# A decoder layer in f32: the first normalised x turned by a product with a diagonal matrix, and its squares split over two engines

### What is the reference?

```python
def rmsnorm(x, g):
    y = x * lax.rsqrt(jnp.mean(x * x, axis=-1, keepdims=True) + EPS)
    return y * g

h = rmsnorm(x, norm_mix)                 # the part that the change touches
proj = h @ w_in                          # [256, 1024] @ [1024, 2824]
qa, ka, va, qb, kb, vb, ob, ib, fb = jnp.split(proj, IN_SPLITS, axis=-1)
mix = concatenate([swa_sink_attention(qa, ka, va, ...), mlstm_chunkwise(...)])
x = x + mix @ w_out
x = x + cross_attention(rmsnorm(x, norm_cross), rmsnorm(mem, norm_mem), w_cq, w_ck, w_cv) @ w_co
hz = rmsnorm(x, norm_moe)
for e in range(N_EXPERTS):               # 32 experts, 6 MB of weights each
    he = jax.nn.silu(hz @ w_exp_gate[e]) * (hz @ w_exp_up[e])
    y = y + comb[:, e:e + 1] * (he @ w_exp_down[e])
return rmsnorm(x + y, norm_final)
```

### What does the change do?

The square sum of tile 0 is split: VectorE takes columns 0 to 511, ScalarE columns 512 to 1023, and the mean is put together by one instruction with the epsilon. The tiles are no longer scaled. VectorE instead writes the identity scaled by the tile's roots, a 128x128 diagonal matrix, into a part of `u` that is free then, and TensorE multiplies each 128x128 piece of the unscaled x by it, which gives the same bank contents as before: the piece turned and scaled. These are ordinary f32 matmuls in place of transposes. On VectorE the second mean and the second diagonal matrix now stand ahead of the copy of the gains to `vecs`.

```diff
+        roots_of_x = [u_f[:, 1024 * (t + 1) - P:1024 * (t + 1)] for t in range(NT)]
@@ ScalarE
+            act.wait_ge(s_x[0], 16)
+            did(nc.scalar.activation(xn[:, 0, 512:1024], x_sb[:, 0, 512:1024], ACT.Square, scale=D ** -0.5, accum_out=ss[:, 1:2]), s_sq1)
             act.wait_ge(s_x[1], 16)
-            did(nc.scalar.activation(xn[:, 1, :], x_sb[:, 1, :], ACT.Square, scale=D ** -0.5, accum_out=ss[:, 2:3]), s_sq1)
-            act.wait_ge(s_root, 2)
-            did(nc.scalar.activation(xn[:, 1, :], x_sb[:, 1, :], ACT.Copy, scale=rs[:, 1:2]), s_xn1)
+            did(nc.scalar.activation(xn[:, 1, 0:1024], x_sb[:, 1, :], ACT.Square, scale=D ** -0.5, accum_out=ss[:, 2:3]), s_sq1)
@@ TensorE
             for t in range(NT):
-                pe.wait_ge(s_xn1 if t else s_xn, 1)
+                pe.wait_ge(s_xn, t + 1)
                 for half in range(2):
-                    transposes(f"xT{t}{'ab'[half]}", [xn[:, t, (4 * half + k) * P:(4 * half + k + 1) * P] for k in range(4)])
+                    b = open_job(f"xT{t}{'ab'[half]}")
+                    for i in range(4):
+                        k = 4 * half + i
+                        mm = nc.tensor.matmul(b[:, i * P:(i + 1) * P], x_sb[:, t, k * P:(k + 1) * P], roots_of_x[t], start=True, stop=True)
+                    close_job(f"xT{t}{'ab'[half]}", mm)
@@ VectorE
             dve.wait_ge(s_x[0], 16)
-            did(V.tensor_tensor_reduce(xn[:, 0, :], x_sb[:, 0, :], x_sb[:, 0, :], 1.0 / D, 0.0, ALU.mult, ALU.add, ss[:, 0:1]))
+            did(V.tensor_tensor_reduce(xn[:, 0, 0:512], x_sb[:, 0, 0:512], x_sb[:, 0, 0:512], 1.0 / D, 0.0, ALU.mult, ALU.add, ss[:, 0:1]))
             settle()
-            did(V.tensor_scalar(ms[:, 0:1], ss[:, 0:1], EPS, None, ALU.add), s_mean)
+            dve.wait_ge(s_sq1, 1)
+            did(V.scalar_tensor_tensor(ms[:, 0:1], ss[:, 0:1], EPS, ss[:, 1:2], ALU.add, ALU.add), s_mean)
+            dve.wait_ge(s_ident, 16)
             dve.wait_ge(s_root, 1)
-            did(V.tensor_scalar(xn[:, 0, :], x_sb[:, 0, :], rs[:, 0:1], None, ALU.mult), s_xn)
-            dve.wait_ge(s_sq1, 1)
+            did(V.tensor_scalar(roots_of_x[0], ident, rs[:, 0:1], None, ALU.mult), s_xn)
+            dve.wait_ge(s_sq1, 2)
             did(V.tensor_scalar(ms[:, 1:2], ss[:, 2:3], EPS, None, ALU.add), s_mean)
+            dve.wait_ge(s_root, 2)
+            did(V.tensor_scalar(roots_of_x[1], ident, rs[:, 1:2], None, ALU.mult), s_xn)
             b = filled(dve, "rows")
             did(V.tensor_copy(vecs, b[:, 0:R_ALL]), freed("rows", "dve"))
             settle()
```

More of the change, by code:

```diff
@@ L315, in hymba_layer @@
         s_out = sem("s_out")
-        s_sq1, s_xn1 = sem("s_sq1"), sem("s_xn1")
+        s_sq1 = sem("s_sq1")
         s_filled = [sem(f"s_filled{i}") for i in range(8)]
```

### What does the profiler show before the change?

The page is one execution under the profiler, slowest core; times in us unless marked ns, Lnnn a source line. Parts: engine busy times, 40 slices in busy tenths (PEclk is TensorE's granted clock), DMA queues, the critical chain, the costliest instruction groups (busy, mean ns, idle before and its releaser), DMA issues.

```text
span 706.4 us, 8945 instructions
## 1 busy us (share of the span) xinstructions
PE 580.7 (82%) x3735; PEld 355.4 (50%) x3735; DVE 222.3 (31%) x538; ACT 89.9 (13%) x201; POOL 7.9 (1%) x19
## 2 busy tenths in 40 slices
PE   5999999999999999996864957649576595965985
PEld 5875568888998885441431413314142241423422
DVE  2367347858646563121201102011120101201011
ACT  2122213101022031110100001000010000101012
POOL 0000000000000000000000000000000000000000
PEclk9999999999999999997988889788897887988899
DMA  8999251410954798999999999999999999999993
GB/s 299 384 389 237 67 178 62 156 70 1 351 220 161 340 393 319 431 427 430 425 427 427 430 428 425 428 426 427 430 429 428 428 426 428 427 427 425 420 405 139
DMA packets 39789, 239.61 MB, mean 339 GB/s; under 512 B 4815, under 2 KB 7236, under 8 KB 26820
## 3 DMA queue, kind: packets, MB, share of 16 engines
q1 hardware_dynamic: 38316, 237.51, 82.5%
q10 hardware_dynamic: 1432, 1.51, 1.1%
HBM read 237.76 MB, written 1.25 MB: 338 GB/s over the span
## 4 chain that ended last, share of the span: by engine, by line
PE 59%; DMA 34%; SPq 3%; DVE 2%; issue 1%; ACT 0%; POOL 0%; POOLq 0%; DVEq 0%; ACTq 0%
DMA arena<-in_w_exp_up_dram 21%; DMA ring<-in_w_exp_up_dram 11%; PE bank L726 11%; PE bank L1589 9%; PE bank L1359 8%; PE bank L707 5%; PE bank L784 4%; PE bank L1373 4%; PE bank L762 4%; PE bank L1585 4%; SPq L494 3%; PE bank L1433 2%; PE bank L1347 2%; DMA arena<-in_w_exp_down_dram 2%; PE bank L1642 1%; PE bank L1622 1%
## 5 line engine op out<-in xcount | busy, mean ns | idle before, releaser
L726 PE MATMUL bank<-ring,arena 128*32 128x512 f32 x608 | 138.7, 692 | 53.3 <-DMA arena<-in_w_exp_up_dram 35.7
L726 PE MATMUL bank<-arena 128*32 128x512 f32 x416 | 122.6, 718 | 51.9 <-DMA ring<-in_w_exp_up_dram 36.7
L1039 DVE TENSOR_TENSOR arena<-bank,arena 128x256 f32<-128x256 f32 x32 | 13.6, 425 | 310.0 <-PE bank L707 310.0
L726 PEld LDWEIGHTS bank<-ring,arena 128*32 128x32 f32 x608 | 34.4, 125 | 97.3 <-issue 97.3
L726 PEld LDWEIGHTS bank<-arena 128*32 128x32 f32 x416 | 29.9, 129 | 106.3 <-issue 103.8
L707 PEld LDWEIGHTS bank<-arena 128*128 128x128 f32 x512 | 58.5, 192 | 14.1 <-issue 13.4
L707 PE MATMUL bank<-arena 128*128 128x64 f32 x512 | 61.0, 277 | 0.0
L762 PE MATMUL bank<-arena 128*128 128x512 f32 x128 | 57.8, 594 | 1.3 <-ACT arena L646 1.3
L1359 PE MATMUL bank<-arena,ring 128*128 128x256 f32 x256 | 56.5, 379 | 0.0
L1359 PEld LDWEIGHTS bank<-arena,ring 128*128 128x128 f32 x256 | 48.2, 190 | 7.4 <-issue 1.1
L1589 PE MATMUL bank<-ring,arena 128*128 128x256 f32 x192 | 42.9, 380 | 0.2 <-DVE arena L1991 0.2
(11 more groups left out here) (228 smaller groups left out, 539.1 us busy)
## 6 DMA issues: line engine op xcount, KB each, us to landing
ring<-in_w_exp_up_dram SPq DMA_DIRECT2D x17, 2048.0 KB, 37.9
ring<-in_w_exp_gate_dram SPq DMA_DIRECT2D x15, 2048.0 KB, 34.3
arena<-in_w_exp_gate_dram SPq DMA_DIRECT2D x13, 2048.0 KB, 35.1
ring<-in_w_exp_down_dram SPq DMA_DIRECT2D x13, 2048.0 KB, 30.6
arena<-in_w_exp_down_dram SPq DMA_DIRECT2D x13, 2048.0 KB, 29.7
arena<-in_w_exp_up_dram SPq DMA_DIRECT2D x12, 2048.0 KB, 38.4
ring<-in_w_in_dram SPq DMA_DIRECT2D x5, 2048.0 KB, 15.7
arena<-in_w_exp_down_dram SPq DMA_DIRECT2D x7, 1024.0 KB, 23.4
```

Of the source, the lines that this page charges most:

```text
L726: mm = nc.tensor.matmul(bank[6][32 * j:32 * j + 32, :], xe[:, k, SLOTS * e:SLOTS * (e + 1)], w[j][:, (k % 4) * 512:(k % 4 + 1) * 512], sta ...
```

### What were the times without the change?

| | before |
|---|---|
| median of 3 runs | 707.96 us (707.76 to 708.19) |
| profiled execution | 708.21 us, span 706.4 us |
| TensorE matmul busy | 580.7 us (82%) |
| VectorE busy | 222.3 us (31%) |
| ScalarE busy | 89.9 us (13%) |
| chain that ended last | PE 59%, DMA 34%, SyncE queue 3%, DVE 2% |
| DMA, 33 to 60 us / 60 to 200 us / 300 to 400 us | 365 / about 128 / 427 GB/s |
| granted TensorE clock, 4 to 300 us / 300 to 400 us | 1.00 / 0.86 of full speed |

### What happened to the run time?

Change in run time: +0.21%.

The change made the kernel slower by 0.2%: the ratio to the kernel before is 1.0021, with a 95% interval of 1.0011 to 1.0031. Of 708 us that is 1.5 us (0.8 to 2.2). The medians of 15 runs each are 710.21 us (709.19 to 714.52) after and 709.47 us (707.76 to 710.68) before. The kernel before, run more often, reads higher than in the three runs that the prediction started from, so the ratio, and not the distance to 707.96 us, tells what the change did.

What follows compares the result with a forecast made beforehand. The prediction took TensorE to bound the front from the first projection on and the weight stream to bound the experts. A projection 0.55 us sooner gave 707.96 - 0.55 = 707.4 us, range 706.7 to 708.2 us.

Steps and rivals of the forecast that it cites:

- What bounds the kernel, and that a shift of the first projection reaches the end: From the first projection on: TensorE bounds the front, the weight stream the experts; moving the projection moves the end about equally.
- TensorE begins to turn x near 6.8 us instead of 7.61 us: Start of the kernel, tile 0: transposes begin near 6.8 us, before 7.61 us, right behind those of the gains.
- The second tile's diagonal matrix comes near 8.1 us: Tile 1 before the projection: diagonal near 8.1 us, scaled tile before 9.4 us; first evacuation near 8.45 instead of 8.84 us.
- The products cost about 20 ns more each and stay hidden: TensorE's turning of x: products in place of transposes cost about 20 ns more each and stay hidden.
- VectorE paces the start of the projection, near 10.9 us: Before the first projection: three 0.77 us evacuations, small gaps, no wait for TensorE, end near 10.9 us, 0.55 us sooner.
- The strongest way to a loss: Before the projection: late ScalarE, gains' copy held until about 8.9 us, slower products pace evacuations; 0.4 us later, 708.4 us.
- The range: Whole kernel time: 706.7 to 708.2 us around the predicted 707.4 us.

### Why was the prediction wrong?

The forecast was 707.4 us, 0.55 us faster than before, with a range of 706.7 to 708.2 us; measured were 710.21 us, and slower by 0.21% (0.11 to 0.31%), where slower by over 0.2% had been given a chance of 0.05. The main cause is the price of the products at the start of the kernel. Sixteen f32 products of 128x128 took 5.90 us (369 ns each) where sixteen transposes took 3.56 us (222 ns each), because a product is two TensorE instructions where a transpose is one, and because 20 of the 32 ran at about 222 ns each, half the rate that TensorE has later (121 ns each). With transposes put back in their place and everything else of the change kept, the first projection started at 10.72 us instead of 12.55 us, and the kernel took 707.93 us, ratio 0.9992 (0.9982 to 1.0003) against 1.0021 (1.0011 to 1.0031) for the change.

Point by point:

- **What bounds the kernel, and that a shift of the first projection reaches the end: right.** The first projection went from 11.44 to 12.55 us, and the first long wait of the experts' stages from 322.68 to 323.78 us. Over five kernels (transposes in place of the products, TensorE kept busy ahead of the products, the shared squares alone, the change, the change without the shared squares) the start of the first projection and the whole time keep the same order up to the noise: starts of 10.72, 10.84, 11.12, 12.55 and 13.42 us go with ratios of 0.9992, 0.9991, 0.9995, 1.0021 and 1.0022. The traces have it more finely: in the same order the first long wait for experts' weights begins at 322.08, 322.06, 322.35, 323.78 and 324.63 us, against 322.68 us before, so that a shift of the first projection arrives there whole to within 0.12 us, a gain as well as a loss. The 1.11 us of the trace lies within the measured 0.8 to 2.2 us; what more there may be, the runs can't resolve.
- **With the first tile's squares shared and its scaling gone, TensorE begins to turn x near 6.8 us instead of 7.61 us: right.** It began at 6.71 us.
- **The second tile's diagonal matrix comes near 8.1 us, VectorE copies the gains behind it and can evacuate from about 8.45 us: right for VectorE and ScalarE.** The matrix was complete at 8.13 us and the copy ended at 8.27 us; the first evacuation started only at 8.83 us, because it waited 0.56 us for TensorE. With the shared squares alone the projection started at 11.12 us, and ScalarE still had to wait 0.62 us for tile 1, so that its added half cost nothing.
- **The products cost about 20 ns more each and stay hidden: this step failed.** The difference was 369 - 222 = 147 ns each. The prediction names no rows for the 20 ns. They are what is left when the 222 ns of a transpose, from rows at 7.6 to 11.2 us, are taken from the 242 ns of two instructions in a row at 15 us (32 instructions of 136 columns in 3.87 us), which sets a transpose at the slow rate against a product at the fast one. Each at its own rate, the prices are about: transpose 222 ns slow and 109 ns fast (16 in 1.75 us near 77 us); product 444 ns slow (two of 222 ns) and 242 ns fast. At either rate a product costs about twice a transpose. (The 222 ns hold for sixteen transposes of which the last three were faster; with sixteen slow ones in an unbroken row, in the kernel with transposes of the unscaled x, it was 3.62 us / 16 = 226 ns.) A sum with the slow price for all sixteen would have read 6.7 + 16 x 0.444 = 13.8 us for the end of the products, well behind the 11.44 us at which the projection had started; that the rate rises on the way made it 12.6 us.
- **VectorE paces the start of the projection, near 10.9 us: wrong in the kernel as changed, and right once the products ran fast.** When twelve products of ones kept TensorE busy from 1.04 us on, the products of the change took 3.88 us in all, the four evacuations ran from 8.36 us without a wait, the projection started at 10.84 us, and the kernel took 708.19 us, ratio 0.9991 (0.9982 to 1.0000). So the sum of the other terms held, and the one mis-sized term turned the sign.
- **The strongest way to a loss** was said to be a late ScalarE, a gains' copy held until 8.9 us and slower products that then pace the evacuations, with a start 0.4 us later. That the products pace the evacuations is what came, but without the delay on ScalarE, and the start was 1.11 us later.
- **The range** was too narrow also because the kernel before has a median of 709.47 us over 15 runs, up to 710.68 us, where three runs had spanned 0.43 us. That didn't decide it: the ratio of 1.0021 on the 707.96 us that the prediction started from is 709.4 us, outside the range as well.

The Trainium skill, in "FP8 and Floating Point Precision", section "TensorE Precision Notes", says that a true f32 product takes four passes through the array. Four passes of 128 columns, at one column for each clock, would be an estimated 213 ns at 2.4 GHz and 427 ns at 1.2 GHz; the traces have 242 and 444 ns. The trace has products of two instructions, and the passes within one aren't visible in it.

The slow rate at the start is shown by the runs: the same instructions on the same data took 421 ns (median) when TensorE had hardly worked before, and 275 ns after 5.5 us of products. The Trainium skill, in "TensorE: Matmul & The Clock Gate", section "Part 1: The HAM clock gate", says that TensorE's clock is at half rate by default and that activity releases it. By that page the first instructions belong to the lower of the two levels, 1.2 GHz; the ratio 222 to 109 ns of the transposes agrees with it, though the profile prints a granted clock of 1.00 there. The same page's "Part 4: PE-mode transpose" says that the full clock doesn't engage in transpose mode; here transposes ran at 109 ns each near 77 us, and in the kernel before the rate rose within the sixteen transposes themselves (421 ns at first, 273 ns for the last two), with nothing but transposes on TensorE up to then; the measurement decides.

### What carries over to other kernels?

Take the price of an operation from rows of the same kind at the same time of the kernel: here one transpose cost 222 ns at 8 us and 109 ns at 77 us, and a price from either mixed with one from the other hid a factor of two. Count the instructions as well, since a transpose by a real f32 product with a diagonal matrix saves the scaling on another engine (0.75 us and 1.15 us here) but doubles TensorE's work, and near the start that work stands directly ahead of everything else. When a shorter wait on one engine is bought with longer work on the next, lay out both chains to the common release before adding up: the evacuations could start at 8.3 us, but the products weren't done before 12.6 us.

### What did the runs show of the hardware that was not expected?

The profile prints a granted clock of 1.00 for the whole stretch from 4 to 15 us of the kernel before, and from 7 to 12 us of the kernel after, in which the rate of TensorE's instructions changed by a factor of two. Windows of 1 us of the kernel after (window and length, busy us and instructions of PE, PEld, DVE, ACT, POOL, then granted clock, DMA share, GB/s; an instruction counts in each window that it touches) show the change only in the counts:
```profile
9.00:10.00 1.00, 1.00 (x6) 1.00 (x6) 0.52 (x1) 0.00 (x0) 0.00 (x0) 1.00 1.09 307
10.00:11.00 1.00, 1.00 (x7) 1.00 (x6) 0.53 (x1) 0.00 (x0) 0.00 (x0) 1.00 1.06 391
11.00:12.00 1.00, 1.00 (x11) 1.00 (x10) 0.41 (x2) 0.00 (x0) 0.00 (x0) 1.00 1.05 387
```
At the start of a kernel the durations of equal instructions therefore tell more than this column. The moment of the rise wasn't fixed either: between 10.6 and 10.9 us in the kernel before, near 11.2 us in the kernel after, near 12.8 us with the change's products but the first tile's squares whole on VectorE, and by 7 us with TensorE busy from 1.04 us on. What sets the moment stays open.
